# State-space heads in two groups of eight, with B, C and four heads prepared between the dense units, and part of the elementwise work on GpSimd

**Profile.** The page is one execution under the profiler, slowest core; times in us unless marked ns, Lnnn a source line. Parts: engine busy times, 40 slices in busy tenths (PEclk is TensorE's granted clock), DMA queues, the critical chain, the costliest instruction groups (busy, mean ns, idle before and its releaser), DMA issues.

```text
span 2394.0 us, 34284 instructions
## 1 busy us (share of the span) xinstructions
PE 2256.0 (94%) x14552; PEld 1641.9 (69%) x14552; DVE 1242.2 (52%) x1629; ACT 808.4 (34%) x1201; POOL 381.7 (16%) x265
## 2 busy tenths in 40 slices
PE   8998998997789989999899999999999999999998
PEld 5677885322223327877677699898787668989976
DVE  5785554300000006465865598486453749938745
ACT  3533232110111015123452354243342836514424
POOL 1001002100001000000000154262100024615310
PEclk9999999999999999999999999999999999999999
DMA  7123316999999994222111122333222012233330
GB/s 298 62 86 118 139 71 270 394 420 420 419 418 420 420 380 175 80 97 88 36 59 65 57 94 101 108 106 109 106 92 84 1 53 80 96 108 106 108 112 36
DMA packets 59020, 388.76 MB, mean 162 GB/s; under 512 B 7739, under 2 KB 7867, under 8 KB 17008
## 3 DMA queue, kind: packets, MB, share of 16 engines
q1 hardware_dynamic: 52896, 375.29, 41.0%
q0 software_dynamic: 5104, 8.09, 0.9%
q10 hardware_dynamic: 864, 3.15, 0.4%
HBM read 383.13 MB, written 13.63 MB: 166 GB/s over the span
## 4 chain that ended last, share of the span: by engine, by line
PE 78%; DMA 10%; DVE 6%; ACT 2%; SPq 1%; issue 1%; POOL 0%; DVEq 0%; POOLq 0%; ACTq 0%
PE psD L3575 38%; PE psD L2661 8%; PE psA L2661 8%; DMA ring<-w_moe 8%; PE psD L1424 7%; PE psA L3575 3%; DMA arena<-w_moe 1%; PE psA L1424 1%; SPq L804 1%; PE psA L2645 1%; PE psA L3650 1%; DVE ring_r L3174 1%; PE psA L3807 1%; PE psA L3867 1%; ACT ring_r L2956 1%
## 5 line engine op out<-in xcount | busy, mean ns | idle before, releaser
L3575 PE MATMUL psD<-rounded,ring_r 128*128 128x512 f32 (+1 forms) x3192 | 761.8, 399 | 6.6 <-DVE ring_r L3174 3.2
L3575 PEld LDWEIGHTS psD<-rounded,ring_r 128*128 128x128 f32 (+1 forms) x3192 | 596.1, 187 | 167.7 <-issue 16.7
L1424 PE MATMUL psD<-ring,arena 128*32 128x512 f32 x1568 | 178.7, 599 | 29.9 <-DMA ring<-w_moe 29.4
L3174 DVE TENSOR_TENSOR ring_r<-ring,ring_r 128x2048 fp32r<-128x2048 f32 (+2 forms) x71 | 159.0, 2240 | 82.4 <-ACT ring_r L2956 80.5
L2661 PE MATMUL psD<-rounded,fast_r 128*128 128x256 f32 x1680 | 199.5, 279 | 0.0
L2661 PE MATMUL psA<-rounded,fast_r 128*128 128x256 f32 x1680 | 199.3, 279 | 0.0
L1424 PE MATMUL psD<-arena 128*32 128x512 f32 x1504 | 173.7, 602 | 26.6 <-DMA arena<-w_moe 24.5
L2661 PEld LDWEIGHTS psA<-rounded,fast_r 128*128 128x128 f32 x1680 | 197.7, 188 | 0.4
L2661 PEld LDWEIGHTS psD<-rounded,fast_r 128*128 128x128 f32 x1680 | 197.6, 188 | 0.1
L2956 ACT ACTIVATE ring_r<-ring 128x2048 fp32r<-128x2048 f32 (+2 forms) x71 | 131.7, 1855 | 192.8 <-PE psD L3575 172.8
L3575 PE MATMUL psD<-rounded,fast_r 128*128 128x512 f32 x792 | 185.4, 395 | 0.0
(11 more groups left out here) (556 smaller groups left out, 2725.5 us busy)
## 6 DMA issues: line engine op xcount, KB each, us to landing
ring<-w_dense SPq DMA_DIRECT2D x134, 1024.0 KB, 5.0
ring<-w_moe SPq DMA_DIRECT2D x49, 2048.0 KB, 33.9
arena<-w_moe SPq DMA_DIRECT2D x47, 2048.0 KB, 33.8
ring<-w_dense SPq DMA_DIRECT2D x16, 768.0 KB, 4.3
ring<-w_dense SPq DMA_DIRECT2D x16, 640.0 KB, 4.0
arena<-pair_rows SPq DMA_DIRECT2D x8, 512.0 KB, 7.9
arena<-x_t SPq DMA_DIRECT2D x1, 2048.0 KB, 8.2
token_rows<-arena ACTq DMA_DIRECT2D x4, 512.0 KB, 11.0
```

Of the source, the lines that this page charges most:

```text
L1424: mm = pe.matmul(bank_[32 * g:32 * g + 32], rows(g), weights(g), start=start, stop=stop_)
L3174: dve.tensor_tensor(lo_, src, hi, ALU.subtract).then_inc(sem("w_lo"), 1)
L3575: mm = pe.matmul(out, w[a], x[b], start=start and i == 0, stop=stop_ and i == 2)
```

**Timings so far.**

| what | value |
|---|---|
| time, median of 3 | 2395.68 us (2392.88 to 2398.24) |
| the profiled execution | 2395.72 us; its span in the trace 2394.0 us |
| busy share of the span | PE 94%, DVE 52%, ACT 34%, POOL 16% |
| granted PE clock, mean | 0.985 of full speed |
| PE busy in 1125 to 1155 us (xbc units) | 29.3 of 30 us |
| PE busy in 1185 to 1210 us (pairs of heads) | 17.6 of 25 us |
| DVE busy in 1185 to 1210 us | 23.9 of 25 us |
| ACT busy in 1185 to 1210 us | 18.3 of 25 us |
| POOL busy in 1085 to 1230 us | 0 |

**Task.**

```python
xbc = jax.nn.silu(causal_dwconv(xbc, conv_w) + conv_b.astype(xbc.dtype)).astype(f32)
# xs: 16 heads x 64; bm, cm: 2 groups x 128 states; 8 heads share a group
...
xdt = xs * dt[..., None]
a_cs = jnp.cumsum(da, axis=2)
seg = a_cs[:, :, :, None] - a_cs[:, :, None, :]
decay_ls = jnp.exp(jnp.where(causal, seg, -jnp.inf))
cb = jnp.einsum('bclgn,bcsgn->bclsg', cm, bm)
y_diag = jnp.einsum('bclsgr,bcsgrp->bclgrp', cb[..., None] * decay_ls, xdt)
decay_to_end = jnp.exp(a_cs[:, :, -1:] - a_cs)
chunk_states = jnp.einsum('bclgn,bclgrp->bcgrpn', bm, xdt * decay_to_end[..., None])
chunk_decay = jnp.exp(a_cs[:, :, -1])
# h_in: running state before each chunk, from chunk_states and chunk_decay
y_off = jnp.einsum('bclgn,bcgrpn->bclgrp', cm, h_in) * jnp.exp(a_cs)[..., None]
y = y_diag + y_off + xs * d_skip.astype(f32).reshape(SSD_GROUPS, SSD_HPG)[:, :, None]
```

**Change tried.** The six xbc units are computed in the order 4, 5, 0, 1, 2, 3, so B and C are ready first. B's transposes and the product of B and C now follow the third unit; the decays of heads 0 to 3 are spread after the fourth. ACT and DVE prepare heads 0 and 1 after the convolution of x unit 1, and heads 2 and 3 after that of x unit 2. After z0 the remaining stage goes in two groups of eight heads: rows, values, scaled rows and states of group 0, then the values of group 1, then heads 4 to 15, with the states of group 1 among them. GpSimd makes the scaled rows (six of 512 columns instead of three of 1024 on DVE) and the CE product of every odd head. PE alternates the two heads of a pair within each chunk. Buffers move in memory accordingly (left out here, with the two small functions `rows_of` and `chunk_states`, which hold the old loops for one group).

```diff
+XBC_ORDER = (4, 5, 0, 1, 2, 3)
+XBC_TILES = [2 * j + b for j in XBC_ORDER for b in range(2)]
...
-    a += [("bct", c) for c in range(4)] + [("xst", c, h) for c in range(4) for h in range(2)]
-    a += [("cb", g) for g in range(2)]
-    a += [("stt", c, g) for c in range(3) for g in range(2)]
-    a += [("acs", h) for h in range(16)]
+    a += [("bct", c) for c in range(4)] + [("cb", g) for g in range(2)] + [("acs", h) for h in range(4)]
+    a += [("xst", c, 0) for c in range(4)] + [("stt", c, 0) for c in range(3)] + [("xst", c, 1) for c in range(4)]
+    a += [("acs", h) for h in range(4, 10)] + [("stt", c, 1) for c in range(3)] + [("acs", h) for h in range(10, 16)]
...
+            def odd_head(h):
+                pool.wait_ge(sem("seg_exp"), h)
+                pool.tensor_tensor(CE[h % 4], CE[h % 4], BC[:, 2 + h // 8, :], ALU.mult).then_inc(sem("head_ce"), 1)
+
+            odd_head(1)
+            odd_head(3)
+            pool.wait_ge(sem("last_exp"), 2)
+
+            def scaled_rows(g):
+                for c in range(3):
+                    value, old = ("xst", c, g), ("stt", c - 1, 0)
+                    pool.wait_ge(freed(value), AUX_NO[value] // 4 + 1)
+                    if g == 1 and c > 0:
+                        ready(pool, old)
+                    pool.tensor_tensor(xde(c, g).rearrange("p (h v) -> p h v", h=8),
+                                       XDT[:, c, 512 * g:512 * g + 512].rearrange("p (h v) -> p h v", h=8),
+                                       dee[:, c, 8 * g:8 * g + 8].unsqueeze(2).to_broadcast([P, 8, HD]), ALU.mult)\
+                        .then_inc(sem("xde"), 1)
+
+            scaled_rows(0)
+            scaled_rows(1)
+            for h in range(5, 16, 2):
+                odd_head(h)
...
+            for i, q in enumerate(XBC_TILES):
+                g, b = ("xbc", q // 2), q % 2
+                if b == 0:
+                    ahead.enter(g)
+                    group_ready(act, g)
+                if q == 0:
+                    for c in range(4):
+                        n_ = ("bct", c)
+                        ready(act, n_)
+                        act.activation(BTOK[:, c].rearrange("p g n -> p (g n)"), bank(n_)[:, 0:256], ACT.Copy)\
+                           .then_inc(freed(n_), 1)
+                dst = YS2[:, q, :] if q < 8 else BC[:, q - 8, :]
+                act.activation(dst, dbank(g)[:, b, :], ACT.Identity, scale=pc("conv_w", 36 + q),
+                               bias=pc("conv_b", q)).then_inc(sem("conv_a"), 1)
+                act.wait_ge(sem("conv_b"), i + 1)
+                act.activation(dst, dst, ACT.Silu).then_inc(sem("xbc_done"), 1)
+                if b == 1:
+                    ahead.leave(g)
+                if q in (3, 5):
+                    odd_head(q - 2)
+                    even_head(q - 3)
+
+            def first_state(g):
+                n_ = ("stt", 0, g)
+                ready(act, n_)
+                act.activation(HIN[0][:, 512 * g:512 * g + 512], bank(n_), ACT.Copy).then_inc(freed(n_), 1)
+
+            first_state(0)
+            for h in range(4, 16, 2):
                 odd_head(h + 1)
                 even_head(h)
+                if h == 8:
+                    first_state(1)
...
-            def scaled_rows(c):
-                if c == 2:
-                    ready(dve, ("stt", 0, 1))
-                dve.tensor_tensor(XDE[c % 2].rearrange("p (h v) -> p h v", h=16),
-                                  XDT[:, c, :].rearrange("p (h v) -> p h v", h=16),
-                                  dee[:, c, :].unsqueeze(2).to_broadcast([P, 16, HD]), ALU.mult)\
-                   .then_inc(sem("xde"), 1)
-
-            for c in range(3):
-                scaled_rows(c)
...
                 dve.wait_ge(sem("seg_exp"), h if h % 2 == 1 else h + 2)
-                dve.tensor_tensor(CE[h % 4], CE[h % 4], BC[:, 2 + h // 8, :], ALU.mult).then_inc(sem("head_ce"), 1)
+                if h % 2 == 0:
+                    step(dve.tensor_tensor(CE[h % 4], CE[h % 4], BC[:, 2 + h // 8, :], ALU.mult))
                 dve.tensor_tensor(GB[h % 4], GB[h % 4], CBM[h // 8], ALU.mult).then_inc(sem("head_g"), 1)
 
-            for h in range(0, 16, 2):
+            def head_pair(h):
                 head_start(h)
                 head_end(h + 1)
                 head_end(h)
-                if h >= 2:
-                    head_out(h // 2 - 1)
+
+            for i, q in enumerate(XBC_TILES):
+                g, b = ("xbc", q // 2), q % 2
+                dst = YS2[:, q, :] if q < 8 else BC[:, q - 8, :]
+                if b == 0:
+                    ahead.enter(g)
+                if q == 0:
+                    for n in range(2):
+                        n_ = ("cb", n)
+                        ready(dve, n_)
+                        take(n_, dve.tensor_tensor(CBM[n].rearrange("p (c t) -> p c t", c=4),
+                                                   bank(n_).rearrange("p (c t) -> p c t", c=4),
+                                                   pair[:, 1, :].unsqueeze(1).to_broadcast([P, 4, P]), ALU.mult))
+                dve.wait_ge(sem("conv_a"), i + 1)
+                for t in (1, 2, 3):
+                    step(dve.scalar_tensor_tensor(dst[:, t:SEQ], dbank(g)[:, b, 0:SEQ - t],
+                                                  pc("conv_w", 12 * (3 - t) + q), dst[:, t:SEQ], ALU.mult, ALU.add))
+                dve.nop().then_inc(sem("conv_b"), 1)
+                if b == 1:
+                    done_with(g)
+                    ahead.leave(g)
+                if q in (3, 5):
+                    head_pair(q - 3)
+            dve.wait_ge(sem("last_exp"), 2)
+
+            def values(g):
+                for c in range(4):
+                    n_ = ("xst", c, g)
+                    ready(dve, n_)
+                    take(n_, dve.tensor_tensor(
+                        XDT[:, c, 512 * g:512 * g + 512].rearrange("p (h v) -> p h v", h=8),
+                        bank(n_).rearrange("p (h v) -> p h v", h=8),
+                        dtt[:, c, 8 * g:8 * g + 8].unsqueeze(2).to_broadcast([P, 8, HD]), ALU.mult))
+
+            def states(g):
+                hs_ = slice(512 * g, 512 * g + 512)
+                first = ("stt", 0, g)
+                dve.wait_ge(freed(first), AUX_NO[first] // 4 + 1)
+                for c in (1, 2):
+                    n_ = ("stt", c, g)
+                    step(dve.tensor_tensor(HIN[c][:, hs_].rearrange("p (h v) -> p h v", h=8),
+                                           HIN[c - 1][:, hs_].rearrange("p (h v) -> p h v", h=8),
+                                           dec[:, 8 * g:8 * g + 8, c:c + 1].to_broadcast([P, 8, HD]), ALU.mult))
+                    ready(dve, n_)
+                    take(n_, dve.tensor_tensor(HIN[c][:, hs_], HIN[c][:, hs_], bank(n_), ALU.add))
+                dve.nop().then_inc(sem("hin"), 1)
+
+            values(0)
+            states(0)
+            values(1)
+            for h in range(4, 16, 2):
+                head_pair(h)
+                if h == 4:
+                    head_out(0)
+                if h == 8:
+                    states(1)
+                head_out(h // 2 - 1)
...
-            for j in range(6):
+            for j in XBC_ORDER[0:3]:
                 dense(("xbc", j), xr)
-            dense(("z", 0), xr)
-            pe.wait_ge(sem("xbc_done"), 12)
+            pe.wait_ge(sem("xbc_done"), 4)
             for c in range(4):
                 out = aux(("bct", c))
...
+            dense(("xbc", XBC_ORDER[3]), xr)
...
             for h in range(4):
                 spread(h)
+            for j in XBC_ORDER[4:6]:
+                dense(("xbc", j), xr)
+            dense(("z", 0), xr)
+            pe.wait_ge(sem("xbc_done"), 12)
+            rows_of(0)
+            pe.wait_ge(group_freed(("xbc", XBC_ORDER[-1])), GROUP_NO[("xbc", XBC_ORDER[-1])] // 2 + 1)
+            last = ("xst", 3, 0)
+            pe.wait_ge(freed(last), AUX_NO[last] // 4 + 1)
             keep_clock(YD[0], 2)
-            pe.wait_ge(sem("hin"), 1)
+            chunk_states(0)
+            rows_of(1)
+            keep_clock(YD[0], 3)
             for j in range(8):
+                if j == 3:
+                    chunk_states(1)
                 for h in (2 * j + 4, 2 * j + 5):
                     if h < 16:
                         spread(h)
-                out = YD[j % 2]
                 if j >= 2:
                     pe.wait_ge(sem("yd_taken"), j - 1)
-                pe.wait_ge(sem("head_ce"), 2 * j + 2)
+                if j == 4:
+                    last = ("xst", 3, 1)
+                    pe.wait_ge(freed(last), AUX_NO[last] // 4 + 1)
                 pe.wait_ge(sem("head_g"), 2 * j + 2)
-                for o_ in range(2):
-                    h = 2 * j + o_
-                    for c in range(4):
-                        cs = slice(P * c, P * c + P)
-                        dst = out[HD * o_:HD * o_ + HD, cs]
```

(71 more changed lines are left out.)

**After the run.** New time over old: 1.0019, so close to no change.

| | before | after |
|---|---|---|
| time, median of 20 | 2396.25 us (2392.22 to 2398.24) | 2399.91 us (2397.65 to 2403.62) |
| ratio | 1 | 1.0019 (95% interval 1.0013 to 1.0025) |
| span of the profiled execution | 2394.0 us | 2399.2 us |
| first xbc unit to the end of z0 | 81.3 us | 87.2 us |
| end of z0 to the first warm-up of z1 | 59.5 us | 59.3 us |

The kernel became slower by 0.19%. The last three rows are read from the start of the first xbc unit, of the transposes behind z0, and of the warm-up matmul ahead of z1: 1073.73, 1155.03 and 1214.51 us before, 1075.63, 1162.87 and 1222.16 after. The dense stretch paid 5.9 us, as forecast; the stage behind it, which was to give back 10 us, gave 0.2. In these two profiles the sum grew by 5.75 us, more than the 3.7 us between the medians; the profiled execution of the changed kernel took 2400.99 us, 1.1 us over its median.

The account below looks back on a forecast made before the run. PE was taken to bound the xbc units, DVE and its handoffs with ACT the stretch behind z0. A 10 us gain there less 6 us paid in the dense stretch made about 4 us faster: 2391.5 us, range 2382 to 2400.

Parts of the forecast that it names:

- Gain there about 10 us: From z0's end to the end of the warm-up matmuls, 60.4 us before: work leaving this stretch saves about 10 us net.
- The cost in the dense units: In the xbc units: about 3.5 us of PE work moved in, 2 to 4 us of PE stall, more table changes; together 6 us.
- The four heads: Two pairs of heads taken out of the stretch behind z0: 8.8 us gained there, 2 to 4 us of PE stall before.
- a pair would not get shorter: Odd CE products leave DVE, 0.69 us per pair, but fill its time during ACT's exponentials; a pair stays near 4.4 us.
- The way in which it was to end slower: Pairs delay splits by 4.4 us each, with table loads, and GpSimd's rows take 2.5 us each: about 2401 us; slower 0.18.

**Why the prediction was wrong.**

It forecast 4 us faster; the kernel is about 4 us slower (2399.9 against 2396.3 us, ratio 1.0019).

**The main cause.** The five warm-up matmuls that keep PE's clock up came to stand in the chain of waits. Before, PE waited another 1.1 us for DVE after the first of them, so they were free. After, they stand in PE's queue between the values and the chunk states and again ahead of the spreads of heads 4 and 5, with the work that they delay ready behind them: 3.75 us of warm-ups, all of it with the first chunk state ready to start, and 2.6 us more, about 1.7 of it after the values were there. Leaving out these five alone brought the time back to that of the kernel before (ratio 0.9998, interval 0.9989 to 1.0007), about 5.0 us by the times and 5.7 in the traces. That is shown; so the change without them is even, and not yet the gain that was forecast. They are not the only way to win the loss back: with the odd CE products back on DVE alone the ratio was 1.0003, 3.8 us less, and with DVE's split of z1's weights behind the values alone 1.0007, 2.9 us less. Each of these three has an uncertainty of about 2.6 us, so the times do not rank them; one profile of each gives 5.7, 2.2 and 2.3 us. They overlap: all three and an early table load together gave 7.9 us.

**The step that failed** is "Gain there about 10 us", the saving in the stage behind z0. It was taken from the durations of the work that leaves the stage: 8.8 us for two pairs and 10 us for B's transposes and copies, the B-C product and half of the path from the rows to the states, less 6 us for the states of group 1 and GpSimd's rows and 3 us for a weight split. PE's warm-ups, its clock, and the wait of heads 4 and 5 for the first pair were put at nothing. The stage went from 59.5 to 59.3 us. From the end of z0 to DVE's first work on a pair it took 20.9 us instead of 19.1, though B's transposes, the B-C product and the states of group 1 no longer lie in it (PE's matmuls of the first pair, 1.7 us, now do). What filled it: 3.7 us until the values could start, because DVE first finished a weight split (the forecast had 3 for that); the idle PE this left, 4.84 us, after which the granted clock was 0.50; and the warm-ups at that clock. Then six pairs and a set of states took 38.4 us where eight pairs had taken 40.3. In the first of these pairs DVE and ACT started from idle: heads 4 and 5 need the buffers of heads 0 and 1, so they wait until PE has finished the first pair, and ACT loads its Exp table (1.28 us) only then; the kernel before loaded it early, with a one-column Exp while it waited, a line that the change drops. ACT sat idle 8.7 us up to that point.

**The cost in the dense units came out right, in part by luck**: 6 us forecast, 81.3 to 87.2 us measured. It is 2.7 us for B's transposes and the B-C product, 1.1 us for four spreads, and 3.45 us of wait for z0's weights, less 1.4 us of smaller waits that are gone, which the forecast did not have. About 0.6 us of that wait comes from GpSimd holding DVE up (below): with the odd products on DVE it was 2.83 us. What the profile of the changed kernel does not show is that this wait can also cost the clock. In the four variants that kept this wait (2.8 to 3.5 us), z0 took 14.0, 12.8, 14.2 and 12.9 us, with a granted clock of 0.50 at its start, and the dense stretch 88.0 to 90.0 us; in the changed kernel's own profile z0 took 11.4 at full clock. The same wait thus costs 0 to 2.8 us more. The Trainium skill (TensorE: Matmul & The Clock Gate, "What's actually happening") says that a clock gate, set by how busy the array has been recently, gives it 1.2 or 2.4 GHz. These four profiles agree, 1.2 GHz after the wait and 2.4 GHz again later in z0, while the changed kernel's own profile shows 2.4 GHz throughout after a wait of the same length.

**The four heads were worth moving.** The forecast put 8.8 us of gain against 2 to 4 us of stall. With the warm-ups in the chain, putting these heads back behind z0 changed nothing that can be measured (1.0022 against 1.0019); without them it cost 5.8 us, with an uncertainty of some 3 (1.0022 against 0.9998). In the profiles, having them in the dense units shortens the stage behind z0 by 1.9 us with the warm-ups (59.3 against 61.2) and by 7.4 us without (51.0 against 58.4). So the gain was there and was largely held up behind the warm-ups. Its size stays open: after the longer dense stretch the profiles without warm-ups leave 1.7 us of it. The theory that the traces first suggested, that the heads break even, does not fit the times.

**That a pair would not get shorter was right.** Forecast 4.4 us, measured 4.53; with the odd CE products back on DVE it is 4.41, the old value. It is as argued: DVE's odd product had filled its wait for ACT, and without it DVE stands idle until ACT's second exponential of the even head (L1841) is done. In the pair at 1191.78 DVE's even product then takes its usual 0.69 us:

```profile
1194.23 0.69 DVE L2199 TENSOR_TENSOR arena<-arena 128x512 f32<-128x512 f32 x1 [0.58 <-ACT arena L1841]
```

**Not foreseen was that GpSimd holds DVE up.** DVE's products of two SBUF tiles, 0.69 us each, took up to 1.37 us while GpSimd ran its own (1.26 us alone, 1.80 beside DVE). In this timeline of the changed kernel, DVE's product is ready at 1188.36 but ends at 1189.73, 0.55 us after GpSimd's ends at 1189.18:

```profile
1187.40 1.78 POOL L1761 TENSOR_TENSOR arena<-arena 128x512 f32<-128x512 f32 x1 [5.42 <-ACT arena L1834]
...
1188.36 1.37 DVE L2199 TENSOR_TENSOR arena<-arena 128x512 f32<-128x512 f32 x1 [0.31 <-ACT arena L1841]
```

In four of the eight pairs such a product stands in the chain of waits, the two in the dense units and the first and the last behind z0. Together they are 2.5 us over 0.69 us each, an estimate from these rows; putting the odd products back on DVE shortened the time from the first xbc unit to z1 by 2.2 us.

```profile
1138.65 1.26 DVE arena L2199
...
1153.90 1.26 DVE arena L2199
...
1188.36 1.39 DVE arena L2199
...
1215.83 1.37 DVE arena L2199
```

The Trainium skill (SBUF — State Buffer, "Who interferes with whom") states the rule: a DVE instruction with two SBUF inputs and a GpSimd instruction that reads SBUF exclude each other. The trace agrees: the one that starts second ends late; and the values, of which one input lies in PSUM, kept their 0.69 us each beside GpSimd's scaled rows.

**The way in which it was to end slower did not happen.** That was the pairs delaying the splits by 4.4 us each and GpSimd's rows taking 2.5 us each. The wait was 3.45 us in all, and the rows took 1.04 us, less than the 1.65 us or more of the forecast.

**What stays open.** With the warm-ups out, the split behind the values, the odd products on DVE and the Exp table loaded early, the kernel was 3.4 us faster than before (ratio 0.9986, interval 0.9977 to 0.9995) and the stage 50.5 us, 9 of the 10 us that had been forecast; without the warm-ups alone it was 51.0. In both profiles z0 ran longer ahead of it (12.9 and 14.0 us instead of 11.4), under which DVE could finish earlier work, so not all of the stage's gain is gain of the kernel. How much each of the last three gives on top was not settled one by one, and the early table load was never run alone. That the buffers of four heads hold heads 4 and 5 is read from the trace and the waits in the code; a kernel with more buffers was not tried.

**What to carry to other kernels.**

An instruction that only keeps a clock up, or only waits its turn, is free as long as something else ends last; after any change of order, look in the chain of waits for whether it has become the end. A stage's gain is not the durations of what leaves it: walk the new chain from its start, queue by queue, with the buffers that the first item of each engine waits for. And before an elementwise product goes to GpSimd, see whether it and DVE's neighbours at that moment read two SBUF tiles.

**What was not expected of the hardware.**

- DVE's 128x512 product of two SBUF tiles: 0.69 us alone, up to 1.37 us beside one of GpSimd; GpSimd's 1.26 us alone, up to 1.80 us. Here both lose.
- A wait of PE of 3.4 us left the granted clock at 1.00 in one profile and at 0.50 in two others with the same wait; z0's 48 matmuls took 11.44 us or 14.04 and 14.20.
- With the two heads of a pair alternating within each chunk, the pair's 28 matmuls took 1.75 us (1200.05 to 1201.80) instead of 2.86 (1186.33 to 1189.19 before), both at full clock. This part of the change was not run alone; in most pairs DVE and ACT, not these matmuls, stand in the chain.
- GpSimd's 128x512 scaled rows, with one input broadcast over 64 columns, took 1.04 us each; the nearest row of before had been 1.65 us.
